# Attention in a two-layer encoder kernel: values as the stationary operand, turned probabilities streaming, a pair of heads in the two column halves of TensorE

## What was changed

In `attend` the operands change places: the values of a head (128 keys x 64 channels) are stationary, and its turned probabilities (128 keys x 128 queries) stream. The result has the channels on the partitions already. Head 2g is written to partitions 0 to 63 and head 2g + 1 to partitions 64 to 127 of one 128x128 tile of PSUM; `attend(g)` does both heads, alternating within each block, after both are turned. `turn_outputs`, `O_tok` and `TURNED` go.

The inverse sums now have to stand along the columns (queries), equal for the 64 channels of a head. `share(g)` writes reciprocals of 128x128, each head's sum repeated 64 times, `turn_share(g)` transposes that tile, ScalarE's `keep_share(g)` copies it to SBUF, and VectorE's `output(g)` multiplies the outputs of the pair, 128x128, by it. `outputs_hi` and `outputs_lo` make the parts of each pair, now out of SBUF, one pair later in the loops; the output tiles wait for one pair's part each.

```diff
-        def o_ps(n):
-            return PS[:, 5, HW:HW + DH] if n % 2 == 0 else PS[:, 7, P:P + DH] if n < 2 * PAIRS - 3 else PS[:, 3, 0:DH]
+        def o_ps(g):
+            return PS[:, 7, P:2 * P] if g < PAIRS - 2 else PS[:, 3, 0:P]
+        SHARE_PS = PS[:, 5, HW:HW + P]
...
-                pe.wait_ge(at_ready, [i for i, (_, pairs) in enumerate(TURNED) if k in pairs][0] + 1)
+                pe.wait_ge(at_ready, k + 1)
...
-            def turn_outputs(i):
...
+            def turn_share(g):
+                pe.wait_ge(share_ready, g + 1)
+                pe.wait_ge(negm_ready, min(2 * g + 4, 2 * PAIRS))
+                if g:
+                    pe.wait_ge(share_kept, g)
+                pe.transpose(SHARE_PS, share_cols, ident).then_inc(share_turned, 1)
...
                     if a and g >= 2:
-                        pe.wait_ge(o_ready, n - 4)
-                    elif g - 2 in TURNED_IN:
-                        pe.wait_ge(at_ready, TURNED_IN[g - 2] + 1)
+                        pe.wait_ge(share_kept, g - 1)
...
                     if a == 0 and g < PAIRS - 1:
-                        pe.wait_ge(o_ready, n)
+                        pe.wait_ge(o_ready, g)
...
-            def attend(g, a):
-                n = 2 * g + a
-                pe.wait_ge(pt_ready, n + 1)
-                if a == 0:
-                    pe.wait_ge(negm_ready, min(n + 4, 2 * PAIRS))
-                cols = slice(DH * n, DH * (n + 1))
+            def attend(g):
+                pe.wait_ge(pt_ready, 2 * g + 2)
+                if g == PAIRS - 2:
+                    pe.wait_ge(negm_ready, 2 * PAIRS)
+                if g == PAIRS - 1:
+                    pe.wait_ge(o_ready, g)
                 for b in range(WB):
-                    last = pe.matmul(o_ps(n), PT[a][:, P * b:P * (b + 1)], V1[:, b, cols],
-                                     start=(b == 0), stop=(b == WB - 1))
+                    for a in (0, 1):
+                        n, own = 2 * g + a, slice(DH * a, DH * (a + 1))
+                        last = pe.matmul(o_ps(g)[own, :], V1[:, b, DH * n:DH * (n + 1)], PT[a][:, P * b:P * (b + 1)],
+                                         start=(b == 0), stop=(b == WB - 1))
                 last.then_inc(o_done, 1)
...
                     out_unit(g + 3 - PAIRS, 0)
-                if g in TURNED_IN:
-                    turn_outputs(TURNED_IN[g])
-                attend(g, 0)
                 turn_probs(g, 1)
+                turn_share(g)
...
                     out_tile(3, 0, 0)
-                attend(g, 1)
+                attend(g)
             out_tile(3, 1, 0)
-            turn_outputs(len(TURNED) - 1)
...
-                    act.wait_ge(o_done, 2 * PAIRS)
+                    act.wait_ge(o_done, PAIRS)
...
-            def outputs_hi(i):
-                of, k = ot_ps(i)
-                act.wait_ge(ot_done, i + 1)
-                act.copy(AT_hi[:, k, :].rearrange("p g n -> p (g n)"), of).then_inc(at_hi, 1)
+            def keep_share(g):
+                act.wait_ge(share_turned, g + 1)
+                act.copy(share_of[g % 2], SHARE_PS).then_inc(share_kept, 1)
+            def outputs_hi(g):
+                act.wait_ge(o_ready, g + 1)
+                act.copy(AT_hi[:, g, :], O_pair[g % 2]).then_inc(at_hi, 1)
...
                     copy_probs(2 * g)
+                    if g:
+                        outputs_hi(g - 1)
                     split(U_K1B + g + 4)
-                    if g in TURNED_IN:
-                        outputs_hi(TURNED_IN[g])
                     copy_probs(2 * g + 1)
+                    keep_share(g)
...
-            def output(n):
-                dve.wait_ge(o_done, n + 1)
-                dve.wait_ge(share_ready, n // 2 + 1)
-                dve.tensor_scalar(O_tok[:, DH * n:DH * (n + 1)], o_ps(n), row[:, 32 + n:33 + n], None,
-                                  ALU.mult).then_inc(o_ready, 1)
+            def output(g):
+                dve.wait_ge(o_done, g + 1)
+                dve.wait_ge(share_kept, g + 1)
+                dve.tensor_tensor(O_pair[g % 2], o_ps(g), share_of[g % 2], ALU.mult).then_inc(o_ready, 1)
...
-                dve.reciprocal(row[:, 32 + 2 * g:34 + 2 * g], row[:, 16 + 2 * g:18 + 2 * g]).then_inc(share_ready, 1)
+                sums = row[:, 16 + 2 * g:18 + 2 * g].rearrange("p (a o) -> p a o", o=1)
+                dve.reciprocal(share_cols.rearrange("p (a n) -> p a n", a=2),
+                               sums.to_broadcast([P, 2, DH])).then_inc(share_ready, 1)
...
-                if g in TURNED_IN:
-                    outputs_lo(TURNED_IN[g])
+                if g:
+                    outputs_lo(g - 1)
                 if g + 2 == PAIRS:
                     split(U_OUT1 + 4)
-                output(2 * g)
                 if g + 3 < PAIRS:
                     keys_in(g + 3)
                 else:
                     split(U_OUT1 + {5: 2, 6: 5, 7: 8}[g])
-                output(2 * g + 1)
+                output(g)
```

More of the change, by code:

```diff
@@ L37 @@
 DH = 64
-TURNED = ((3, (0, 1)), (5, (2, 3)), (6, (4, 5)), (7, (6,)), (None, (7,)))
-TURNED_IN = {g: i for i, (g, _) in enumerate(TURNED)}
 OUT1 = [(j, half) for j in range(KT // 2 - 2) for half in (0, 1)] + [
@@ L282, in trunk @@
         Q_s = [alias(f"Q_s{a}", [P, PAIRS, P], F32R, m_at + 4 * (1024 + D * a)) for a in (0, 1)]
-        Q_tok = O_tok = m(3072, D)
+        Q_tok = m(3072, D)
+        O_pair, share_of = ([m(3072 + 2 * P * i + P * j, P) for j in (0, 1)] for i in (0, 1))
+        share_cols = m(3072 + 4 * P, P)
         AT_hi = alias("AT_hi", [P, KT, P], F32R, m_at + 4 * 4096)
@@ L391, in trunk @@
         pt_done, pt_ready, o_done, o_ready = sem("pt_done"), sem("pt_ready"), sem("o_done"), sem("o_ready")
-        ot_done, at_hi, at_ready = sem("ot_done"), sem("at_hi"), sem("at_ready")
+        share_turned, share_kept, at_hi, at_ready = sem("share_turned"), sem("share_kept"), sem("at_hi"), sem("at_ready")
         xt_added, xt_sq, xt_sd, xt_inv, xg_ready = (
@@ L423, in trunk @@
         V1_UNITS = [(U_VQ + KT * half + 2 * j, half, j) for half in (0, 1) for j in range(KT // 2)]
-        def o_ps(n):
-            return PS[:, 5, HW:HW + DH] if n % 2 == 0 else PS[:, 7, P:P + DH] if n < 2 * PAIRS - 3 else PS[:, 3, 0:DH]
-        def ot_ps(i):
-            pairs = TURNED[i][1]
-            return PS[:, 4 if i == len(TURNED) - 1 else 2, 0:P * len(pairs)], slice(pairs[0], pairs[-1] + 1)
+        def o_ps(g):
+            return PS[:, 7, P:2 * P] if g < PAIRS - 2 else PS[:, 3, 0:P]
+        SHARE_PS = PS[:, 5, HW:HW + P]
         def turned_at(k):
@@ L1272, in _ @@
                     else:
-                        outputs_hi(TURNED_IN[g])
                         split(i)
                         copy_probs(2 * g + 1)
+                        keep_share(g)
                         split(i + 1)
+            outputs_hi(PAIRS - 1)
             split(U_IN1 + 2)
-            outputs_hi(len(TURNED) - 1)
             def last_square(i):
@@ L1758, in biased, with outputs_lo @@
                                          3.0e38, ALU.add, ALU.min, row[:, n:n + 1]).then_inc(negm_ready, 1)
-            def output(n):
-                dve.wait_ge(o_done, n + 1)
-                dve.wait_ge(share_ready, n // 2 + 1)
-                dve.tensor_scalar(O_tok[:, DH * n:DH * (n + 1)], o_ps(n), row[:, 32 + n:33 + n], None,
-                                  ALU.mult).then_inc(o_ready, 1)
+            def output(g):
+                dve.wait_ge(o_done, g + 1)
+                dve.wait_ge(share_kept, g + 1)
+                dve.tensor_tensor(O_pair[g % 2], o_ps(g), share_of[g % 2], ALU.mult).then_inc(o_ready, 1)
             def share(g):
                 dve.wait_ge(exp_done, 2 * g + 2)
-                dve.reciprocal(row[:, 32 + 2 * g:34 + 2 * g], row[:, 16 + 2 * g:18 + 2 * g]).then_inc(share_ready, 1)
[L1771 to L1775, removed]
+                sums = row[:, 16 + 2 * g:18 + 2 * g].rearrange("p (a o) -> p a o", o=1)
+                dve.reciprocal(share_cols.rearrange("p (a n) -> p a n", a=2),
+                               sums.to_broadcast([P, 2, DH])).then_inc(share_ready, 1)
+            def outputs_lo(g):
+                dve.wait_ge(at_hi, g + 1)
+                dve.tensor_tensor(AT_lo[:, g, :], O_pair[g % 2], AT_hi[:, g, :].bitcast(F32),
                                   ALU.subtract).then_inc(at_ready, 1)
@@ L1808, in _ @@
                     split(U_OUT1 + {5: 2, 6: 5, 7: 8}[g])
-                output(2 * g + 1)
+                output(g)
                 if PAIRS - 3 <= g < PAIRS - 1:
                     split(U_OUT1 + {5: 3, 6: 6}[g])
-            outputs_lo(len(TURNED) - 1)
+            outputs_lo(PAIRS - 1)
             def residual(half):
```

## The computation

```python
q, k, v = split(h @ w_qkv)                 # 16 heads of 64
# each chunk of 64 tokens attends to itself and the 8 chunks before it
s  = einsum('bnhd,bjhd->bhnj', q_c * 64 ** -0.5, k_b) + bias[rel]
s  = where(valid, s, -1e30)
pr = softmax(s)
o  = einsum('bhnj,bjhd->bnhd', pr, v_b)
x  = x + o.reshape(1024) @ w_out
x  = x + square(relu(rms_norm(x) @ w1)) @ w2
```

## Baseline

| | |
|---|---|
| Time, median of 3 runs | 969.87 us (969.3 to 970.01) |
| The profiled execution, its own time | 970.04 us |
| Its span, slowest core (3) | 968.3 us; the others 967.4 to 968.0 |
| TensorE, matmuls busy | 958.3 us (99%) |
| VectorE busy | 625.0 us (65%) |
| ScalarE busy | 468.9 us (48%) |
| GpSimd busy | 15.8 us (2%) |
| DMA | 114.74 MB, 119 GB/s on the mean |
| Attention's pair loop | 786 to 868 us |
| MLP of layer 1 | 868 to 962 us |

### Its profile

How to read it: one execution, slowest core, us unless ns; L and a number is a source line. 1 busy time by engine, 2 the same in 40 slices (tenths; PEclk the granted TensorE clock), 3 DMA queues, 4 the chain that set the end, 5 groups by cost and what they waited for, 6 DMA issues and landing times.

```text
span 968.3 us, 14916 instructions; the slowest of 8 cores (967.4 to 968.3 us)
## 1 busy us (share of the span) xinstructions
PE 958.3 (99%) x6096; PEld 914.0 (94%) x6096; DVE 625.0 (65%) x896; ACT 468.9 (48%) x760; POOL 15.8 (2%) x33
## 2 busy tenths in 40 slices
PE   8999999999999999999999999999999999999997
PEld 7899999999999999999999999999988899988886
DVE  5775676666887536763576446766543366679896
ACT  5612233344568412761167214753333554579985
POOL 0000000010000000000000000000000011000000
PEclk9999999999999999999999999999999999999999
DMA  8521111152122420242013212231173073298994
GB/s 263 172 66 44 54 57 66 53 159 78 61 66 70 130 85 22 87 132 86 24 66 131 87 66 66 66 132 66 44 250 131 22 230 111 69 314 285 345 322 161
DMA packets 32516, 114.74 MB, mean 119 GB/s; under 512 B 3920, under 2 KB 5072, under 8 KB 32320
## 3 DMA queue, kind: packets, MB, share of 16 engines
q1 hardware_dynamic: 29808, 103.30, 32.5%
q0 software_dynamic: 2496, 10.47, 3.6%
q10 hardware_dynamic: 144, 0.02, 0.0%
HBM read 113.25 MB, written 0.52 MB: 118 GB/s over the span
## 4 chain that ended last, share of the span: by engine, by line
PE 97%; DVE 1%; DMA 1%; ACT 1%; issue 0%; SPq 0%; DVEq 0%
PE PS L516 42%; PE PS L529 21%; PE PS L686 20%; PE PS L804 4%; PE PS L875 2%; PE PS L521 2%; PE PS L865 1%; DMA X<-x_in 1%; PE PS L571 1%; PE PS L850 0%; PE PS L595 0%; PE PS L598 0%; PE PS L584 0%; PE PS L554 0%; PE PS L852 0%; PE PS L929 0%
## 5 line engine op out<-in xcount | busy, mean ns | idle before, releaser
L1002 ACT CAST W_hi<-raw 128x1024 fp32r<-128x1024 f32 x83 | 86.9, 1048 | 138.8 <-PE PS L516 109.5
L516 PE MATMUL PS<-A_hi,W_lo 128*128 128x320 f32 x640 | 145.9, 309 | 0.0
L516 PE MATMUL PS<-A_lo,W_hi 128*128 128x320 f32 x640 | 145.8, 309 | 0.0
L516 PE MATMUL PS<-A_hi,W_hi 128*128 128x320 f32 x640 | 145.8, 309 | 0.0
L1345 DVE TENSOR_TENSOR W_lo<-raw,W_hi 128x1024 fp32r<-128x1024 f32 x83 | 101.2, 1219 | 30.2 <-ACT W_hi L1002 29.0
L516 PEld LDWEIGHTS PS<-A_hi,W_hi 128*128 128x128 f32 x640 | 107.1, 188 | 0.0
L516 PEld LDWEIGHTS PS<-A_hi,W_lo 128*128 128x128 f32 x640 | 107.0, 188 | 0.0
L516 PEld LDWEIGHTS PS<-A_lo,W_hi 128*128 128x128 f32 x640 | 106.9, 188 | 0.0
L1694 DVE TENSOR_TENSOR M<-PS,R 128x640 f32<-128x640 f32 x32 | 26.4, 825 | 97.3 <-PE PS L516 97.3
L686 PE MATMUL PS<-G_lo,W_hi 128*128 128x320 f32 x256 | 79.0, 308 | 0.0
L686 PE MATMUL PS<-G_hi,W_lo 128*128 128x320 f32 x256 | 78.9, 308 | 0.0
(11 more groups left out here) (295 smaller groups left out, 2026.5 us busy)
## 6 DMA issues: line engine op xcount, KB each, us to landing
raw<-weights SPq DMA_DIRECT2D x129, 512.0 KB, 3.6
X<-weights SPq DMA_DIRECT2D x24, 512.0 KB, 11.8
in_g<-weights SPq DMA_DIRECT2D x16, 512.0 KB, 11.5
spare<-weights SPq DMA_DIRECT2D x9, 512.0 KB, 12.2
M<-weights SPq DMA_DIRECT2D x9, 512.0 KB, 12.0
M<-bias_in POOLq DMA_DIRECT2D x13, 320.0 KB, 9.5
X<-x_in SPq DMA_DIRECT2D x8, 320.0 KB, 9.1
X<-x_in POOLq DMA_DIRECT2D x8, 320.0 KB, 9.2
```

What stands on the lines that cost most here:

```text
L516: last = pe.matmul(PS[:, pair_of(c) + half, 0:width], w[:, P * k:P * (k + 1)], x[:, k, first + width * half:first + width * (half + 1)], s ...
L1002: act.copy(w_part(u, 0), landed_at(u)).then_inc(w_hi, 1)
```

## Measured

Change in run time: -0.4%.

The changed kernel takes 965.92 us (median of ten runs), the kernel before 969.94: a ratio of 0.996, with a 95% interval of 0.9949 to 0.997. The prediction was 966.2. The profiled run took 965.72 us, its span is 963.9. One run in ten of the kernel before, two in ten of the changed one and one each of e1, e4 and e5 were 21 to 121 us slower, with a die at a lower clock; they are left out of every ratio, but counted in the medians, which moves those by 0.3 us at most.

A forecast was written before the change was run, and what follows sets the result against it. TensorE, busy 99% of the span, was taken as the bound. Saving 5.1 in `attend`, less 1.3 and 0.5 for new waits, plus 0.5 for vanished ones, gave 3.8: 970.04 to 966.2 us, 8-in-10 range 964.0 to 974.6.

The forecast's parts named there:

- Float32 passes held by a load of 128 columns, 0.106; 0.112 for a stream of 128.: In `attend`, a pass before costs its 128-column load, 0.106 us; a pass streaming 128 columns costs 0.112 us.
- The halves beside each other, 10.5 steps, 1.18.: In `attend`, passes in the two column halves overlap: 10.5 steps of 0.112, 1.18 us a pair.
- Two changes of width at 0.15.: TensorE goes to halves and back around `attend`, 0.15 us each, 0.30 a pair, making the pair 1.48 us.
- Reciprocal of 0.87.: VectorE's reciprocal per pair grows from 128x2 to 128x128, from 0.16 to 0.87 us.
- (a): In the last pairs `out_tile(3, 0, 0)` waits for pair 6's low part: 1.04 us plus 0.27 restart, 1.3 us lost.
- (b): In the last pairs `turn_share(6)` waits for VectorE's reciprocal: 0.2 us and the start, 0.5 us lost with the queueing.
- Two waits that go, 0.5.: Late TensorE waits at 863.2 (0.5 us) and 866.2 (0.25 us) disappear; 0.5 us was counted in the sum.
- All of it passed on.: All 3.8 us saved reach the kernel's end, the weight stream moving 3.3 us earlier and gaining 0.5 elsewhere.
- the weights rival: In the last stage the weight stream's end stays, so only 2.4 us of slack is gained: 967.6 us, chance 0.12.
- the hole: Low DMA share at 874 to 882 us, some 3.3 us lost to full buffers; 0.5 us was to come from it.
- The serial rival: In `attend`, loads or streams of the two halves take turns, 2.54 us a pair: 974.5 us, chance 0.25.
- The floor rival: In `attend`, a load with its pass has a minimum pace, 0.081 us, 1.92 a pair: 969.7 us, chance 0.20.

The follow-up runs named there:

- e1: Changed kernel with both heads' `attend` products accumulated in the low half of TensorE's columns (outputs wrong): 974.08 us, ratio to the kernel before 1.004.
- e4: Changed kernel with VectorE making pair 6's low part ahead of a weight split in the last pair, instead of behind it: 964.93 us, ratio to before 0.9945.
- e5: Changed kernel with 128x2 reciprocals plus a broadcast copy, and the last pair's low part ahead of the weight split: 963.65 us, ratio to before 0.9934.
- e2: Changed kernel with `attend` doing ten passes of one head, then ten of the other, instead of alternating: 970.66 us, ratio to before 1.0009.
- e10: Changed kernel with `attend` doing three blocks of the first head, three of the second, then two and two: 967.66 us, ratio to before 0.9976.
- the detour: Changed kernel with six full-width key matmuls put in the middle of `attend` in pairs 0 to 4: 967.6 us, ratio to before 0.9974.
- e3: Changed kernel with reciprocals made for 128x2 and a broadcast copy filling the 128x128 tile: 964.64 us, ratio to before 0.9944.
- e6: Changed kernel with `attend` doing only the first of five blocks of keys: 960.16 us (two runs), ratio to before 0.9898.
- e8: Changed kernel with `attend` streaming only 64 of the 128 queries (the other outputs missing): 962.59 us (one run).

## Afterwards

### Why the prediction was right

Its sum had 3.8 us saved; 4.0 were measured between the medians and 4.4 in the attention stage. Step by step:

- *Float32 passes held by a load of 128 columns, 0.106; 0.112 for a stream of 128.* Right in kind. In the trace of the kernel before, the passes of `attend` start 0.112 apart (863.40, 863.51, 863.62), as those of the earlier trace rows do that stream twice the columns, so 0.112 is the load's pace in both and 0.106 only a piece of the chain divided by ten. The earlier trace rows could not show what a stream of 128 costs; e1 does, 0.109, and that the two lie so close was luck.
- *The halves beside each other, 10.5 steps, 1.18.* Right in kind, a little large: ten steps of 0.109 = 1.09, since both halves start together. The half step assumed that passes start in the program's order, and they do not (e2, e10).
- *Two changes of width at 0.15.* Right in size, though 0.15 was only the middle of two ends: 1.36 - 1.09 = 0.27 in the pair, 0.36 by the detour. Pair: 1.48 predicted, 1.36 measured; over eight pairs 1.0 us more saved than the sum had.
- *Reciprocal of 0.87.* A little small: the rows it came from are records, and its record lasts 0.95. In a row of operations it takes 0.87 us, where the one of 128x2 took 0.07 (its start at 860.16 to the next at 860.23 in the kernel before), so VectorE had 0.80 more a pair instead of 0.71.
- *(a), `out_tile(3, 0, 0)` 1.3 late.* 1.26, and for the reason given (e4).
- *(b), `turn_share(6)` 0.5 late.* The cause was right (e3), the term too small: 0.85. The 0.2 allowed for VectorE's full queue was the part that was short: the reciprocal began at 850.45, 2.34 after the score matmuls (1.83 predicted), when the five transposes before `turn_share` were all but done. It ended 0.80 after them instead of 0.2; of the start of 0.27 added on top, 0.05 was there.
- *Two waits that go, 0.5.* Both went. The prediction names 0.5 and 0.25 for them and puts 0.5 into its sum; by the starts in the kernel before they were worth 0.33 and 0.24:

```profile
862.76 0.40 PE L529 MATMUL PS<-W_lo,AT_hi 128*128 128x512 f32 x1
863.24 1.33 PE L875 MATMUL PS<-V,M 128*128 128x64 f32 x10
864.38 0.48 PE L529 MATMUL PS<-in_g_hi,AT_hi 128*128 128x512 f32 x1
...
865.73 0.40 PE L529 MATMUL PS<-W_lo,AT_hi 128*128 128x512 f32 x1
866.20 0.47 PE L529 MATMUL PS<-W_hi,AT_hi 128*128 128x512 f32 x1
```

  Without a wait the next start comes 0.23 after the last matmul of a tile (857.33 to 857.56) and 1.06 after the start of ten passes (857.56 to 858.62); here it is 0.48, 1.14 and 0.47. A restart after a wait thus cost 0.08 behind it, not the 0.27 that the prediction read from 1.33 against 1.06.
- With the measured terms: 6.1 - 1.26 - 0.85 + 0.57 = 4.56, against 4.44. The errors of the pair (+1.0) and of (b) (-0.35) took each other partly away, and the medians moved by 4.0 instead of 4.4, as the first stages differ by up to 2 us from one execution to the next: that 965.92 lies so close to 966.2 is in part luck.
- *All of it passed on.* Right: the slack of the last weights was 2.4 before and is 2.73 (split done at 953.34, used at 956.07). One core's slack says little, though: over the eight cores it goes from 1.7 to 3.4 us before and from 1.9 to 3.5 after, so the 2.4 that the weights rival rests on is that of one core. The way it was to be passed on is not borne out: 0.5 us was to come out of the hole, and the hole kept its size. In stretches of 2 us the DMA share was 0.21, 0.61, 0.87, 0.68 before (from 874) and is 0.78, 0.15, 0.85, 0.83, 0.79 (from 868), which is 3.3 and 3.2 us of full transfer lost. The keys of pair 7 were done 3.8 us earlier in the stage instead of 3.3; whether the stream or the slack gave the other 0.6 stays open. That the stream can follow by more is shown by e6.

The serial rival's price came near: e1 is what it described, and 974.08 stands against its 974.5. The floor rival falls with e8. The Trainium skill, TensorE: Matmul & The Clock Gate, Part 3, The mechanism, says that matmuls of different tiles keep the program's order in start and end; the starts in e2 and e10, as they are read above, do not, and the measurement decides.

### What to carry to other kernels

A product whose stationary side is wide and whose streamed side is narrow costs its load; turned around and put in two column halves it cost 1.36 us in place of 2.12 here, and all of that came from the overlap, so the order of issue must alternate within a few instructions. A change of width costs up to some 0.18 us here: gather such work in one place, as `attend` of both heads is. Work moved to a vector engine is free only where TensorE has cover; look for the pairs at the end of the loop that have none, and first at a long operation that can be made short (0.95 to 0.39) or an order that puts what is waited for ahead of what is not.

### What I had not expected

- TensorE starts passes of the free half ahead of the program's order, as the starts of e2 are read above; three passes and two loads were overtaken, and an order worked out from that came out at 1.51 us for 1.50.
- Two loads of 64 columns and two streams of 64 run within 0.058 us.
- A reciprocal of 128x2 with a copy to 128x128 takes 0.39 us by the records, one of 128x128 0.95: the same tile for less than half.
- Taking waits off one engine's queue moved 0.5 of 2.2 us to another engine's.
